# Eighteen of the 22 gate/up pairs of each FFN as seven block products of 256 tokens

## The chip, the cores and the metric

One core of a Trainium2 chip. The metric is the device time of one execution in microseconds; the kernel before is given as the median of three runs. The trace is one profiled execution of it.

## The reference

Two transformer blocks over 512 tokens of width 1024, in float32. The first has two layers: attention (windowed, then a neighbourhood one, both beside an attention over 256 memory tokens) and an FFN; the second is a recurrence (RWKV) beside a convolution, and an FFN. All three FFNs have the same form, and only they change:

```python
h = rms_norm(x, norm_ffn_pre[i])
gu = jnp.einsum('bsd,df->bsf', h, w_gu[i])
f = jnp.einsum('bsf,fd->bsd', jax.nn.silu(gu[..., :D_FF]) * gu[..., D_FF:], w_down[i])
x = x + rms_norm(f, norm_ffn_post[i])
```

D_FF is 2816: 22 blocks of 128. The matrix of gate and up is 1024 x 5632, down is 2816 x 1024.

## The kernel before, in words

Activations lie transposed in SBUF, features on partitions, 512 tokens along the free axis. A weight matrix comes in **panels**: 1024 input features (8 chunks of 128) by 128 output features, 512 KB. Each float32 operand is split into a high part (rounded, of type fp32r) and a low part, the rest; a product is three matmuls, high x high, low x high, high x low (`three`, L2372 to L2374).

A panel goes through four engines. SP loads it into one of three slots of `raw` (L800) when POOL has made the low part of the panel three before it. ACT writes the high part into one of four `w_hi` tiles (L1026, in `split_hi`), POOL subtracts it from `raw` and writes the low part into `w_lo` (L835, in `split_lo`), PE takes both. Each of these lists is written in the order of the panels; the engines are held together by counting semaphores (`used`: panels that PE has done, `hi_done`, `lo_done`, `loaded`), so the order of work on an engine is the order of its code.

An FFN has 22 **pairs** f, a gate panel and an up panel. PE makes each as a group of 24 matmuls of 512 tokens into one of four PSUM banks. DVE multiplies the gate bank by the scale of each token (`spread_s`, L1772), ACT takes SiLU (L1199), DVE scales the up bank (L1778) and multiplies (L1782) into `hid`; ACT and DVE split `hid` into `hid_hi` (L1204) and `hid_lo` (L1766), one pair behind. Then down sums over the 22 blocks. The scale of a token is known late: before the FFN, `joint_in_halves` adds the residual, DVE adds up squares (L1663), PE sums them, ACT takes a root, DVE the reciprocal (L1582), PE turns and spreads it (L2331, inside the fourth group of the FFN), DVE copies it to `spread_s` (L1632).

```python
if raw_before[p] is not None:
    sp.wait_ge(lo_done, raw_before[p] + 1)
...
sp.dma_start(dst, pan.src).then_inc(loaded[raw_slot[p]], 16)
```

## Time and profile before

| | |
|---|---|
| median of three runs | 2337.39 us (2334.93 to 2341.15) |
| span of the profiled execution | 2331.0 us |
| median less that span | 6.4 us |
| PE busy | 2232.4 us (96%), 14692 matmuls |
| DVE, ACT, POOL busy | 1015.4 (44%), 885.3 (38%), 1024.3 (44%) us |
| DMA | 209.88 MB, mean 90 GB/s |
| mean granted clock of TensorE | 0.986 |

The profile has no separate wall time for that execution; its span, from the first instruction to the last, stands for it. Busy shares are means over all stages. The span has three FFNs; their gate/up parts lie at about 253 to 495, 867 to 1109 and 1953 to 2197 us. What a change there is worth is read from these stretches.

### The profile page before, as it was taken

The numbers are of one execution on the slowest core, as the hardware profiler recorded it, in microseconds if no ns is written. First come the engines' busy times: TensorE is split into PE (matmuls) and PEld (weight loads), VectorE is DVE, ScalarE is ACT, GpSimd is POOL, SyncE is SP. The second block draws the span as 40 slices with busy tenths as digits, with TensorE's granted clock in tenths as the row PEclk, the third lists the DMA queues.
The fourth block names the chain that finished last, engine by engine and source line by source line (L and its number), as shares of the span: only waits on it lengthen the run. The fifth ranks groups of instructions, "written<-read, shape, count | busy, mean of one in ns | idle before, by whom it ended". The sixth has DMA issues, their size and how long they took to land.

```text
span 2331.0 us, 36126 instructions
## 1 busy us (share of the span) xinstructions
PE 2232.4 (96%) x14692; PEld 1838.9 (79%) x14692; DVE 1015.4 (44%) x1655; ACT 885.3 (38%) x1506; POOL 1024.3 (44%) x605
## 2 busy tenths in 40 slices
PE   7999999999999999999998999999968999999998
PEld 6867888888986688888886888867757778888888
DVE  6264522211346654222116798726674455322212
ACT  5264532322424654323225222353535445322322
POOL 4423544444543155444446444433430465444443
PEclk9999999999999999999999999999989999999999
DMA  6601343333352023333333333332201432333332
GB/s 176 150 25 37 90 118 93 98 101 100 79 127 73 2 64 100 100 93 95 107 86 109 103 100 93 111 100 78 82 3 40 146 84 79 109 97 93 94 99 70
DMA packets 386295, 209.88 MB, mean 90 GB/s; under 512 B 36927, under 2 KB 378663, under 8 KB 385875
## 3 DMA queue, kind: packets, MB, share of 16 engines
q1 hardware_dynamic: 383011, 196.68, 29.7%
q0 software_dynamic: 2448, 9.70, 1.1%
q8 instruction: 119, 1.95, 0.3%
q10 hardware_dynamic: 672, 1.18, 0.1%
q14 instruction: 45, 0.37, 0.1%
HBM read 196.65 MB, written 12.41 MB: 90 GB/s over the span
## 4 chain that ended last, share of the span: by engine, by line
PE 81%; issue 7%; POOL 6%; DVE 4%; ACT 2%; DMA 0%; ACTq 0%; POOLq 0%; DVEq 0%
PE ps L2372 23%; PE ps L2374 23%; PE ps L2373 23%; POOL w_lo L835 3%; PE ps L2582 2%; PE ps L2567 2%; PE ps L2557 2%; POOL x_res L902 1%; PE ps L2545 1%; POOL u_b L932 0%; PE ps L2952 0%; PE ps L2835 0%; PE ps L2946 0%; PE ps L2445 0%; POOL scratch_z L943 0%
## 5 line engine op out<-in xcount | busy, mean ns | idle before, releaser
L835 POOL TENSOR_TENSOR w_lo<-raw,w_hi 128x1024 fp32r<-128x1024 f32 (+2 forms) x344 | 822.8, 2396 | 886.4 <-ACT w_hi L1026 881.4
L2372 PE MATMUL ps<-h_hi,w_hi 128*128 128x512 f32 (+1 forms) x2112 | 816.6, 387 | 22.2 <-DVE h_lo L1714 4.5
L2373 PE MATMUL ps<-h_hi,w_lo 128*128 128x512 f32 (+1 forms) x2112 | 804.7, 381 | 0.0
L2374 PE MATMUL ps<-h_lo,w_hi 128*128 128x512 f32 (+1 forms) x2112 | 804.6, 381 | 0.0
L1026 ACT ACTIVATE w_hi<-raw 128x1024 fp32r<-128x1024 f32 (+1 forms) x344 | 358.1, 1042 | 1111.9 <-PE ps L2374 1100.1
L2372 PEld LDWEIGHTS ps<-h_hi,w_hi 128*128 128x128 f32 x2112 | 399.0, 189 | 114.9 <-issue 32.6
L2374 PEld LDWEIGHTS ps<-h_lo,w_hi 128*128 128x128 f32 x2112 | 399.1, 189 | 76.6
L2373 PEld LDWEIGHTS ps<-h_hi,w_lo 128*128 128x128 f32 x2112 | 399.4, 189 | 74.8 <-issue 1.2
L2372 PE MATMUL ps<-hid_hi,w_hi 128*128 128x512 f32 (+1 forms) x616 | 221.8, 360 | 0.0
L2374 PE MATMUL ps<-hid_lo,w_hi 128*128 128x512 f32 (+1 forms) x616 | 220.9, 359 | 0.0
L2373 PE MATMUL ps<-hid_hi,w_lo 128*128 128x512 f32 (+1 forms) x616 | 220.9, 359 | 0.0
L1993 DVE SCALAR_TENSOR_TENSOR ps<-u_w,vecs,ps 128x511 f32<-128x511 f32 (+28 forms) x232 | 151.9, 734 | 0.0
L1778 DVE TENSOR_TENSOR hid<-ps,spread_s 128x512 f32<-128x512 f32 x66 | 45.6, 691 | 242.6 <-PE ps L2374 242.6
L1772 DVE TENSOR_TENSOR silu<-ps,spread_s 128x512 f32<-128x512 f32 x66 | 45.6, 691 | 229.4 <-PE ps L2374 229.3
L1596 DVE TENSOR_TENSOR h_sq<-h_sq 128x512 f32<-128x512 f32 x16 | 36.1, 2254 | 248.3 <-ACT h_sq L1131 157.0
L2373 PEld LDWEIGHTS ps<-hid_hi,w_lo 128*128 128x128 f32 x616 | 116.4, 189 | 17.2
L2372 PEld LDWEIGHTS ps<-hid_hi,w_hi 128*128 128x128 f32 x616 | 116.3, 189 | 17.2
L2374 PEld LDWEIGHTS ps<-hid_lo,w_hi 128*128 128x128 f32 x616 | 116.3, 189 | 17.1
L872 POOL TENSOR_TENSOR h_lo<-o_raw,h_hi 128x512 fp32r<-128x512 f32 x16 | 20.4, 1275 | 88.6 <-ACT h_hi L1241 88.6
L1261 ACT ACTIVATE score<-score,row_max 128x257 f32<-128x257 f32 (+3 forms) x96 | 49.5, 517 | 20.0 <-DVE row_max L1827 18.4
L1204 ACT ACTIVATE hid_hi<-hid 128x512 fp32r<-128x512 f32 x66 | 41.8, 633 | 34.9 <-DVE hid L1782 34.9
L1766 DVE TENSOR_TENSOR hid_lo<-hid,hid_hi 128x512 fp32r<-128x512 f32 x66 | 53.8, 815 | 2.9 <-ACT hid_hi L1204 2.6
(360 smaller groups left out, 2457.8 us busy)
## 6 DMA issues: line engine op xcount, KB each, us to landing
raw<-in_w_gu SPq DMA_DIRECT2D x88, 512.0 KB, 3.7
raw<-in_w_in SPq DMA_DIRECT2D x56, 512.0 KB, 3.7
raw<-in_w_down SPq DMA_DIRECT2D x32, 448.0 KB, 3.5
raw<-in_ffn_w_gate SPq DMA_DIRECT2D x22, 512.0 KB, 3.7
raw<-in_ffn_w_up SPq DMA_DIRECT2D x22, 512.0 KB, 3.7
raw<-in_w_in_b SPq DMA_DIRECT2D x20, 512.0 KB, 3.7
raw<-in_w_down SPq DMA_DIRECT2D x16, 512.0 KB, 3.7
raw<-in_w_out SPq DMA_DIRECT2D x16, 512.0 KB, 3.8
```

Of the source, the lines that this page charges most:

```text
L835: nc.gpsimd.tensor_tensor(lo[:, k0:, :], src[:, k0:, :], hi[:, k0:, :].bitcast(f32), ALU.subtract).then_inc(lo_done, 1)
L1026: nc.scalar.activation(w_hi[split_slot[p]][:, k0:pan.kc, :], raw[:, raw_slot[p], k0:pan.kc, :], ACT.Copy).then_inc(hi_done, 1)
L1261: nc.scalar.activation(score[:, b, 0:w], score[:, b, 0:w], ACT.Exp, scale=-1.0, bias=row_max[:, b:b + 1], accum_out=total).then_inc(sg["ex ...
L1766: nc.vector.tensor_tensor(hid_lo[:, f, :], hid[:, f % 2, :], hid_hi[:, f, :].bitcast(f32), ALU.subtract).then_inc(sg["hid_lo_ready"], 1)
L1772: nc.vector.tensor_tensor(silu[:, f % 2, :], ps[:, g % 4, :], spread_s[:, :], ALU.mult).then_inc(bank_free[g % 4], 1)
L1993: nc.vector.scalar_tensor_tensor(u_kk[:, c, s:TOK] if last else acc[:, s:TOK], u_w[:, c, 0:TOK - s], tap(TAPS - 1 - s, c), acc[:, s:TOK], ...
L2372: nc.tensor.matmul(bank, wh[:, k, :], ah[:, part], start=first, stop=False)
L2373: nc.tensor.matmul(bank, wl[:, k, :], ah[:, part], start=False, stop=False)
L2374: return nc.tensor.matmul(bank, wh[:, k, :], al[:, part], start=False, stop=end)
L2557: nc.tensor.matmul(ps[:, i % 4, 0:u["w"]], u["q"], u["k"], start=True, stop=True).then_inc(sg["s_done"], 1)
L2567: last = nc.tensor.transpose(ps[0:m, 4 + k % 2, j * P:(j + 1) * P], score[:, k % SCORE_BUFFERS, off:off + m], ident[:, :])
L2582: ins = nc.tensor.matmul(ps[side(e), 6 + tile % 2, blk * P:(blk + 1) * P], v, pT[0:m, (k + e) % PT_BUFFERS, j * P:(j + 1) * P], start=(j = ...
```

## The change

Pairs 0, 1, 2 and 21 of each FFN stay as they were (`CLASSIC`); the other 18 (`SEVEN`) are computed by another formula. Take a pair as a 2 x 2 matrix of blocks: gate or up by first or second half of the 1024 input features; and the activations as 2 x 2: half of the features by half of the tokens (256). The product of two such matrices takes eight block products; the Strassen-Winograd form takes seven, of sums of blocks:

- four **weight sums** of a pair, 128 x 512 each (`w_sum`, two sets): DVE, `w_sums`. The high parts of the seven blocks come from ACT (`high_part`), the low parts of six from POOL (`low_parts`), the low part of the seventh, A22 (up panel, second half), from DVE (`low_of_a22`).
- four **token sums** (`t_sum`, of 4 x 256), once an FFN: DVE, `gated_sums`, from copies that ACT makes (`later_left`); split into `t_hi` (ACT) and `t_lo` (two on DVE, two on POOL).
- PE makes the products A11, A12, S2, S1, S3, S4, A22 in this order, 12 matmuls of 256 tokens each, into three banks of one of two sets. Some are added up in their bank; between, ACT copies a bank to `kept` (three times a pair) and DVE adds `kept` to a bank (C11, C22, C12).

The `w_hi` and `w_lo` tiles are handed out in halves, eight for the seven blocks of a pair. `hid` now holds all 22 blocks, and its high and low parts are made after the last of the 18 pairs, because `t_hi` and `t_lo` lie where `hid_hi` goes. Elsewhere a few semaphores are merged into others.

The diff, cut to its core, in the order SP (before it loads panel p; q is the panel that had the slot), POOL, ACT (a pair p; p + 2 is the next), DVE, PE:

```diff
+A11, A12, S2, S1, S3, S4, A22 = range(7)
...
+                q = raw_before[p]
+                if q in seven_at:
+                    sp.wait_ge(lo_done, low_counts[place_of[q, A12]])
+                    sp.wait_ge(sg["w_by_dve"], dve_weights[seven_at[q], 3])
+                elif q is not None and q - 1 in seven_at:
+                    sp.wait_ge(sg["w_by_dve"], dve_weights[seven_at[q - 1], "low"])
...
+            def low_parts(p):
+                for j in range(PRODUCTS):
+                    if j == A22:
+                        continue
...
+                    pool.wait_ge(hi_done, place_of[p, j] + 1)
+                    pool.wait_ge(used, split_after[p, j])
+                    nc.gpsimd.tensor_tensor(split_of(w_lo, p, j), src, split_of(w_hi, p, j).bitcast(f32), ALU.subtract
+                                            ).then_inc(lo_done, 1)
...
+                    for j in range(PRODUCTS):
+                        if j == A11:
+                            keep(0, p, j, x, C11)
+                        if j == S2:
+                            keep(1, p, j, x, C12)
+                        if j == S1:
+                            keep(2, p, j, z, C22)
+                        if j == A22:
+                            gated_to(act, s, GATE)
+                            silu_of(f)
+                        if f != SEVEN[-1]:
+                            high_part(p + 2, j)
...
             def ffn(post, version, gain, tag):
-                prenorm_late(post, version, gain)
+                joint_in_halves(post, version, gain)
+                gated_sums(no, post[0], gain)
+                rstd()
+                keep_spread()
...
+                def w_sums(p, pair):
...
+                    if pair == 0:
+                        nc.vector.scalar_tensor_tensor(to[0], raw_half(p + 1, 0), -1.0, raw_half(p + 1, 1), ALU.mult, ALU.subtract
+                                                       ).then_inc(sg["w_by_dve"], 1)
+                        dve.wait_ge(sg["w_by_dve"], dve_weights[s, 0])
+                        nc.vector.scalar_tensor_tensor(to[1], to[0], -1.0, raw_half(p, 0), ALU.mult, ALU.subtract
+                                                       ).then_inc(sg["w_by_dve"], 1)
+                    else:
+                        nc.vector.tensor_tensor(to[2], raw_half(p, 0), raw_half(p + 1, 0), ALU.subtract).then_inc(sg["w_by_dve"], 1)
+                        dve.wait_ge(sg["w_by_dve"], dve_weights[s, 1])
+                        nc.vector.tensor_tensor(to[3], raw_half(p, 1), to[1], ALU.subtract).then_inc(sg["w_by_dve"], 1)
...
+                for f in SEVEN:
+                    if f != SEVEN[0]:
+                        gated(f - 1)
+                    if f != SEVEN[-1]:
+                        w_sums(p + 2, 0)
...
+                    nc.vector.tensor_tensor(g[:, 0:HALF], ps[:, y, 0:HALF], kept[:, 0, :], ALU.add).then_inc(sg["gated"], 1)
+                    if f != SEVEN[-1]:
+                        w_sums(p + 2, 1)
+                    low_of_a22(p)
...
+                    nc.vector.tensor_tensor(hid[:, f, HALF:TOK], ps[:, x, 0:HALF], kept[:, 2, :], ALU.add).then_inc(sg["gated"], 1)
...
+                    nc.vector.tensor_tensor(g[:, HALF:TOK], ps[:, z, 0:HALF], kept[:, 1, :], ALU.add).then_inc(sg["gated"], 1)
+                    gated_to(dve, s, C12)
+                    nc.vector.tensor_tensor(g, g, spread_s[:, :], ALU.mult).then_inc(sg["gated"], 1)
...
+                    for j in range(PRODUCTS):
...
+                        if j == A22:
+                            gated_to(pe, s, C22)
+                        pe.wait_ge(hi_done, place_of[p, j] + 1)
+                        if j == A22:
+                            pe.wait_ge(sg["w_by_dve"], dve_weights[s, "low"])
+                        else:
+                            pe.wait_ge(lo_done, low_counts[place_of[p, j]])
...
+                        for k in range(4):
...
+                            nc.tensor.matmul(bank, wh[:, k, :], ah, start=fresh and k == 0, stop=False, skip_group_check=True)
+                            nc.tensor.matmul(bank, wl[:, k, :], ah, start=False, stop=False, skip_group_check=True)
+                            last = nc.tensor.matmul(bank, wh[:, k, :], al, start=False, stop=k == 3, skip_group_check=True)
```

Two places in the order of DVE. First, one pair in the middle of an FFN; before (the last two pairs of the first FFN, so that its end is seen):

```order
L1772 TENSOR_TENSOR silu<-ps,spread_s 128x512 [waits panel_used]
L1766 TENSOR_TENSOR hid_lo<-hid,hid_hi 128x512 [waits hid_hi_ready]
L1778 TENSOR_TENSOR hid<-ps,spread_s 128x512 [waits panel_used]
L1782 TENSOR_TENSOR hid<-hid,silu 128x512 [waits silu_ready,bank_free3]
L1766 TENSOR_TENSOR hid_lo<-hid,hid_hi 128x512 [waits hid_hi_ready]
```

and in the changed kernel from the scaling of one pair's gate to that of the next (`raw` three slots, `w_sum` the sums of the pair after, `kept` ACT's copies, `w_lo` here A22's):

```order
L2083 TENSOR_TENSOR silu<-silu,spread_s 128x512 [waits gated]
L2044 TENSOR_TENSOR silu<-silu,spread_s 128x512 [waits silu_ready]
L2047 TENSOR_TENSOR hid<-ps,silu 128x256 [waits gated,panel_used]
L2048 TENSOR_TENSOR hid<-hid,silu 128x256
L2023 SCALAR_TENSOR_TENSOR w_sum<-raw 128x512 [waits raw_loaded3,w_lo_ready]
L2026 SCALAR_TENSOR_TENSOR w_sum<-w_sum,raw 128x512 [waits raw_loaded2,w_by_dve]
L2072 TENSOR_TENSOR silu<-ps,kept 128x256 [waits kept,panel_used]
L2029 TENSOR_TENSOR w_sum<-raw 128x512 [waits raw_loaded3,raw_loaded2,w_lo_ready]
L2031 TENSOR_TENSOR w_sum<-raw,w_sum 128x512 [waits raw_loaded2,w_by_dve]
L2036 TENSOR_TENSOR w_lo_72<-raw,w_hi_70 128x512 [waits raw_loaded1,panel_used,w_hi_ready]
L2078 TENSOR_TENSOR hid<-ps,kept 128x256 [waits kept,panel_used]
L2081 TENSOR_TENSOR silu<-ps,kept 128x256 [waits kept,panel_used]
```

Four rows a pair have become twelve. The first four finish the pair before (L2048 writes its second 256 tokens), the five rows that write `w_sum` or `w_lo` stand in one run with one addition (L2072) between them, and each begins with a wait for a raw slot or for an earlier sum.

Second, the start of an FFN, between the sums of squares and the first gate; before:

```order
L1663 TENSOR_TENSOR ps<-pre_sq,ps 128x512 [waits pre_sq,dve_own] x5
L1663 TENSOR_TENSOR pre_sq<-pre_sq,ps 128x512 [waits pre_sq,dve_own]
L1582 RECIPROCAL tok_stat<-tok_stat 128x4 [waits std_ready]
L1632 COPY spread_s<-ps 128x512 [waits spread_done]
L1772 TENSOR_TENSOR silu<-ps,spread_s 128x512 [waits panel_used,r_copied]
L1778 TENSOR_TENSOR hid<-ps,spread_s 128x512 [waits panel_used]
L1782 TENSOR_TENSOR hid<-hid,silu 128x512 [waits silu_ready,bank_free1]
```

and in the changed kernel:

```order
L1856 TENSOR_TENSOR pre_sq<-pre_sq,ps 128x512 [waits pre_sq,dve_own]
L1963 SCALAR_TENSOR_TENSOR t_sum<-x_res,vecs,later_left 128x256 [waits t_by_act] x4
L1967 SCALAR_TENSOR_TENSOR t_sum<-x_res,vecs,t_sum 128x256 [waits t_steps]
L1967 SCALAR_TENSOR_TENSOR t_sum<-x_res,vecs,t_sum 128x256 x3
L1970 SCALAR_TENSOR_TENSOR t_sum<-x_res,vecs,later_left 128x256 x4
L1974 SCALAR_TENSOR_TENSOR t_sum<-x_res,vecs,t_sum 128x256 [waits t_steps]
L1974 SCALAR_TENSOR_TENSOR t_sum<-x_res,vecs,t_sum 128x256 x3
L1775 RECIPROCAL tok_stat<-tok_stat 128x4 [waits std_ready]
L1825 COPY spread_s<-ps 128x512 [waits spread_done]
L1999 TENSOR_TENSOR silu<-ps,spread_s 128x512 [waits panel_used,r_copied]
L1988 TENSOR_TENSOR t_lo<-t_sum,t_hi 128x1024 [waits t_steps,t_by_act] x2
```

Sixteen operations of 256 tokens now stand ahead of the reciprocal (L1582, now L1775), and two low parts of 1024 elements between the first gate and the first up.

## Rows read from the trace of the kernel before

**Rows 1.** the page, part 4: shares of the chain that ended last, by engine.
```profile
PE 81%; issue 7%; POOL 6%; DVE 4%; ACT 2%; DMA 0%; ACTq 0%; POOLq 0%; DVEq 0%
```

**Rows 2.** stage table: busy us of PE, PEld, DVE, ACT, POOL; clock; DMA share; GB/s.
```profile
300.00:400.00 100.00, 100.00 (x443) 82.84 (x442) 24.70 (x37) 30.40 (x38) 46.19 (x19) 1.00 0.35 101
```

**Rows 3.** timeline of PE, the same stretch: first and last of 20 (start us, us).
```profile
399.65 0.39 PE L2372 MATMUL ps<-h_hi,w_hi 128*128 128x512 f32 x1
...
403.95 0.39 PE L2373 MATMUL ps<-h_hi,w_lo 128*128 128x512 f32 x1
```

**Rows 4.** timeline of DVE, one pair there; in brackets idle time before, and its releaser.
```profile
331.85 0.69 DVE L1778 TENSOR_TENSOR hid<-ps,spread_s 128x512 f32<-128x512 f32 x1 [4.15 <-PE ps L2374]
...
342.73 0.69 DVE L1778 TENSOR_TENSOR hid<-ps,spread_s 128x512 f32<-128x512 f32 x1 [4.15 <-PE ps L2374]
```

**Rows 5.** timeline of PE, second half of the last down product: first and last of 28.
```profile
2299.76 0.28 PE L2372 MATMUL ps<-hid_hi,w_hi 128*128 128x256 f32 x1
...
2302.99 0.28 PE L2372 MATMUL ps<-hid_hi,w_hi 128*128 128x256 f32 x1
```

**Rows 6.** timeline of POOL, the pair of rows 4.
```profile
338.42 2.40 POOL L835 TENSOR_TENSOR w_lo<-raw,w_hi 128x1024 fp32r<-128x1024 f32 x1 [2.91 <-ACT w_hi L1026]
```

**Rows 7.** groups by form: line, engine, operation, tiles, shapes, count | busy us, mean ns.
```profile
L1204 ACT ACTIVATE hid_hi<-hid 128x512 fp32r<-128x512 f32 x66 | 41.8, 633 | 34.9 <-DVE hid L1782 34.9
...
L1708 DVE SCALAR_TENSOR_TENSOR mix_out<-mix_out,vecs,ps 128x256 f32<-128x256 f32 x32 | 14.8, 472 | 4.4 <-PE ps L2457 4.4
...
L1227 ACT ACTIVATE pT<-ps 128x256 f32<-128x256 f32 x28 | 10.6, 377 | 9.5 <-PE ps L2567 9.3
...
L835 POOL TENSOR_TENSOR w_lo<-raw,w_hi 128x512 fp32r<-128x512 f32 x6 | 7.8, 1292 | 5.6 <-ACT w_hi L1026 5.6
```

**Rows 8.** timeline of POOL, the merge after the recurrence.
```profile
1885.89 2.85 POOL L835 TENSOR_TENSOR w_lo<-raw,w_hi 128x1024 fp32r<-128x1024 f32 x1
...
1890.42 1.74 POOL L986 TENSOR_TENSOR u_b<-u_b,u_w 128x512 f32<-128x512 f32 x1
1892.12 2.83 POOL L835 TENSOR_TENSOR w_lo<-raw,w_hi 128x1024 fp32r<-128x1024 f32 x1
```

**Rows 9.** timeline of DVE, the same stretch.
```profile
1886.41 2.89 DVE L2225 TENSOR_TENSOR m_lo<-u_rkk,m_hi 128x512 fp32r<-128x512 f32 x1
1889.22 0.68 DVE L2264 TENSOR_TENSOR u_rkk<-ps,u_rkk 128x512 f32<-128x512 f32 x1
...
1890.93 1.78 DVE L2225 TENSOR_TENSOR m_lo<-u_rkk,m_hi 128x512 fp32r<-128x512 f32 x1
```

**Rows 10.** loads of panels: KB each, median us to landing; all, then two single ones.
```profile
raw<-in_w_gu SPq DMA_DIRECT2D x88, 512.0 KB, 3.7
...
raw<-in_w_gu SPq DMA_DIRECT2D x1, 512.0 KB, 4.5
...
raw<-in_w_gu SPq DMA_DIRECT2D x1, 512.0 KB, 5.1
```

**Rows 11.** timeline of SP: issues of the two single loads of rows 10.
```profile
269.19 0.60 SPq L800 DMA_DIRECT2D raw<-in_w_gu  x1
...
270.84 0.60 SPq L800 DMA_DIRECT2D raw<-in_w_gu  x1
```

**Rows 12.** stage table: the highest DMA rate of a stretch.
```profile
1255.00:1260.00 5.00, 5.00 (x30) 4.32 (x29) 0.18 (x1) 1.21 (x2) 3.51 (x4) 1.00 0.87 305
```

**Rows 13.** timeline of DVE, start of the first FFN.
```profile
266.80 0.69 DVE L1663 TENSOR_TENSOR pre_sq<-pre_sq,ps 128x512 f32<-128x512 f32 x1
271.21 0.18 DVE L1582 RECIPROCAL tok_stat<-tok_stat 128x4 f32<-128x4 f32 x1 [3.71 <-ACT tok_stat L1081]
```

**Rows 14.** timeline of PE there: the transposes of the token scales.
```profile
273.60 1.05 PE L2331 MATMUL ps<-ident,tok_stat 128*128 128x128 f32 x8
```

**Rows 15.** stage table: before and in a fall of the clock.
```profile
1533.00:1536.90 3.90, 1.73 (x8) 0.72 (x6) 3.29 (x5) 3.40 (x4) 1.66 (x2) 1.00 0.56 180
1536.90:1543.70 6.80, 6.80 (x20) 5.54 (x20) 0.18 (x1) 0.26 (x1) 1.25 (x1) 0.50 0.28 83
```

More of the change, by code:

```diff
@@ L45 @@
 BS, NB = 16, 4
+HALF = TOK // 2
+CLASSIC = (0, 1, 2, KF - 1)
+SEVEN = tuple(f for f in range(KF) if f not in CLASSIC)
+A11, A12, S2, S1, S3, S4, A22 = range(7)
+SUM_OF = {S1: 0, S2: 1, S3: 2, S4: 3}
+T_OF = {S1: 0, S2: 1, S3: 2, A22: 3}
 def constants():
@@ L476, in build @@
         raw_before = [before(raw_slot, p) for p in range(len(panels))]
-        split_before = [before(split_slot, p) for p in range(len(panels))]
         loaded_at, count = [], [0] * 4
@@ new lines, in hid_high @@
+                def hid_high(f):
+                    act.wait_ge(sg["hid_ready"], n["hid"] + f + 1)
+                    nc.scalar.activation(hid_hi[:, f, :], hid[:, f, :], ACT.Copy).then_inc(sg["hid_hi_ready"], 1)
+                for i in range(4):
+                    act.wait_ge(sg["t_steps"], 18 * no + 4 * (i + 1))
+                    k = (T_OF[S1], T_OF[S2], T_OF[S3], T_OF[A22])[i]
+                    nc.scalar.activation(t_hi[:, k, :, :], t_sum[:, k, :, :], ACT.Copy).then_inc(sg["t_by_act"], 1)
@@ new lines, in ffn @@
+                first = l.p0 + 2 * SEVEN[0]
+                ahead = {2: (A11, A12), 3: (S2, S1), 4: (S3, S4), 5: (A22,)}
+                for i in range(6):
+                    split_hi(min(l.p0 + i + 3, first))
+                    act.wait_ge(used, upto(l.p0 + i + 1))
+                    if i % 2 == 0:
+                        freed(act, l.g0 + i)
+                        silu_of(i // 2)
+                    split_hi(min(l.p0 + i + 4, first))
+                    for j in ahead.get(i, ()):
+                        high_part(first, j)
@@ L1205, in ffn @@
+                act.wait_ge(used, place_of[l.p0 + 2 * SEVEN[-1], A22] + 1)
+                split_hi(l.p1 + 1)
+                for f in range(6):
+                    hid_high(f)
+                split_hi(l.p1 + 2)
+                freed(act, l.g0 + 6)
+                silu_of(KF - 1)
+                for f in range(6, KF):
+                    hid_high(f)
+                n["hid"] += KF
                 if tag == "2":
```

389 lines of the change are left out of this document (308 added, 81 removed).

## The prediction, made before the changed kernel had run

> **What bounds the kernel now.** I read the page first: 81% of the chain that ended last lies on PE [rows 1]. The stage table says the same of the FFN alone: in a stretch of gate/up work PE is busy for all of 100 us at the full clock, while DVE, ACT and POOL are busy for 25, 30 and 46 us of them [rows 2]. So a gate/up pair costs what its matmuls cost. In the PE timeline 20 starts of 512-token matmuls lie between 399.65 and 403.95 us, 0.226 us apart [rows 3]; 48 of them are 10.87 us, and DVE's row for the up half comes back every 10.88 us (331.85, 342.73) [rows 4]. That is the price of a pair today, and 54 of the 66 pairs are changed.
>
> **PE's part of the change.** A changed pair needs 7 products of 4 chunks with 3 matmuls each, 84 matmuls of 256 tokens, where it had 48 of 512. Tokens streamed fall by an eighth. But 256-token matmuls exist in this trace: 28 starts between 2299.76 and 2302.99 us are 0.1196 us apart, more than half of 0.226 [rows 5]. So 84 x 0.1196 = 10.05 us, and PE gains 0.83 us a pair, 45 us over 54 pairs, if nothing else makes it wait.
>
> **What the other engines get for it, per pair.** POOL had two low parts of 1024 elements (2.40 us [rows 6]), 4.8 us. Now it has six of 512; the nearest row is the form 128x512 at 1.29 us [rows 7], so 7.75 us. ACT gets seven high parts and a SiLU at about 0.63 us and three copies out of PSUM at 0.38 [rows 7]: 6.2 us, under 10.05. DVE had four operations of 0.69 us [rows 4]. It now has twelve: four weight sums, A22's low part and the two scalings of the gate, all 128x512 with both inputs in SBUF (7 x 0.69 = 4.8 us); one such of 256 (at most 0.47); and four of 256 that read PSUM at about 0.47 [rows 7] (1.9). That is 7.2 us, which alone would fit in 10.05.
>
> **The wait that the sums don't show.** DVE and POOL don't run these operations side by side. Around 1886 us, DVE's two-SBUF subtraction takes 2.89 us instead of 0.69 and ends 0.56 us after POOL's operation that began at 1885.89 and took 2.85; the next, at 1890.93, takes 1.78 and ends 0.55 us after POOL's operation of 1890.42 (1.74 us). An operation that reads PSUM (1889.22) takes its 0.68 us in the middle of a POOL operation [rows 8, 9]. POOL in turn takes 1.74 us where 512 elements cost it 1.29 alone: a DVE operation between costs it 0.45. With both always ready they take turns, 1.70 us a turn (1890.42, 1892.12 [rows 8]). A pair of before has two DVE operations with two SBUF inputs (the product into hid and hid's low part) beside two POOL operations, and PE's rows show no wait from it. The change makes that eight beside six.
>
> **The loop that this wait sits in.** There are three raw slots for panels, so both panels of pair s+2 replace the up panel of pair s and the gate panel of s+1. SP's wait for the first is the DVE low part of A22 of pair s, and the second is queued behind it. The weight sums of s+2 need the up panel, the second load. And DVE's order is fixed: four sums of s+2 with one PSUM addition between, then A22's low part of s+1, which frees the slots for s+3. So one turn is: release, two loads, four sums, one addition, one low part; PE needs that low part for its last product, and cannot run ahead of it.
> - Loads: one lands 3.7 us after its issue [rows 10]. For two on each other's heels the nearest rows are the issues at 269.19 and 270.84, which land after 4.5 and 5.1 us, 2.25 us apart [rows 10, 11]: 3.7 + 2.25 = 5.95 at most. At the highest rate in a window, 305 GB/s at 0.87 of the queues' time [rows 12], 512 KB take 1.5 us: 5.2 at least. I take 5.7, nearer the measured pair. DVE has about 4 us of its own work in that time (two additions, two scalings around a SiLU, two products), so the load ends last.
> - DVE after the landing, free of POOL: 5 x 0.69 + 0.47 = 3.9 us. With all five behind a POOL turn: 5 x 1.70 + 0.47 = 9.0. Between: POOL then has the low parts of A11 and A12 of s+2, whose panel landed first, and, once ACT has made their high parts from the finished sums, those of S2 and S1. So the first sum waits for what is left of one (0.8 in all), the second takes a turn (1.7), the addition is free (0.47), the third sum runs while ACT is still at work (0.69), the fourth and the low part take a turn each (1.7, 1.7): 7.05.
>
> Sum 5.7 + 7.05 = 12.75 us a turn, against 10.88: PE stands still for 2.7 us of it. Bounds: 10.05 (PE; the loop at its least is 5.2 + 3.9 = 9.1, under it) and 5.95 + 9.0 = 14.95.
>
> **Start and end of an FFN.** Sixteen subtractions and additions of 256 tokens for the four token sums stand before the reciprocal that begins the token scales. DVE was free at 267.5 us, the reciprocal came at 271.21, and PE reached its transposes of the scales at 273.60 [rows 13, 14]. Sixteen at 0.47 [rows 7] are 7.5 us, so 275.0 us free of POOL, and 277.5 if two of POOL's low parts of 1024, which are due just then, are met: PE waits 1.4 to 4 us; I take 4 an FFN, 12 in all, because the order puts them side by side. The other t work (ACT's four high parts, two low parts each on DVE and POOL) lies beside three unchanged pairs of 10.88 us and costs nothing; without that cover it would be some 5 us on POOL. At the end 22 high and 22 low parts of hid come in one run, 22 x 0.69 = 15 us on DVE; the last unchanged pair (10.9) and the first group of down (22 x 0.68 = 15) cover it, and PE takes them in order, so nothing; with a POOL turn for the few panels made there, at most 3 us an FFN.
>
> **Sum.** Of 18 pairs in an FFN 16 close such a turn and two don't wait for a load: 48 x (12.75 - 10.88) = +90; 6 x (10.05 - 10.88) = -5; three starts +12. Together +97 us on the span of 2331.0, so 2428; the median of the runs shown stands 6.4 us above that span, and I carry the same +97 to it: 2434.
>
> **Rivals.**
> - PE stays the bound (faster). If POOL is done with its low parts when DVE's sums come, a turn is 5.7 + 3.9 = 9.6, under 10.05, and the change gives 54 x 0.83 = 45 less 12: about 2304. For it: POOL's low parts sum to 7.75 us and could end early. Against: the panel that the sums wait for is also what POOL's next low parts wait for, so both start together. It is decided by one number: at a turn of 10.73 gain and starts cancel, which is 1.1 us of waiting for POOL in a turn, less than one full wait. Chance 0.12; a turn close to 10.73, which is no change, has 0.04 more.
> - The port alone, with loads early enough: POOL kept going through six low parts and eight DVE interruptions, 6 x 1.29 + 7 x 0.45 + 0.2 = 11.1 us a pair, 54 x 0.22 + 12: about 2361. For it: the loads may be hidden if the two overlap well. Against: DVE's order above. Chance 0.08. If instead POOL lost DVE's whole 0.69, it would be 6 x 1.29 + 7 x 0.69 + 0.47 = 13.0 and 2464; chance 0.04. The Trainium skill, SBUF — State Buffer, section "SBUF: two separate sides", states the second: the pair of ports that the two share is an exclusive lock for a whole instruction when DVE has two SBUF inputs and GpSimd reads SBUF. By that rule the pair costs 13.0; the trace agrees that one waits for the other, but POOL loses 0.45 and not 0.69, so the trace decides for 11.1.
> - PE's clock falls in the gaps. After 3.9 us in which PE was busy for 1.73, the granted clock is 0.50, half of 2.4 GHz, for 6.8 us [rows 15]. PE does 3.4 us of work less in such a stretch; 2.7 of them vanish in the time that it waits anyway, and 0.7 a turn are left, 48 x 0.7 = 34: about 2468. For it: a gap of 2.7 us in each turn. Against: the gap of a turn follows some ten microseconds of unbroken work, and this is one row. Chance 0.2.
>
> **Numbers.** The forecast as summed has 0.52, so slower in all 0.84 (0.52 + 0.08 + 0.04 + 0.2), no change 0.04, faster 0.12. What a measurement of this kernel can tell from no change is about 0.3%, 7 us. The range goes from 2350 (5.2 us for the loads and two waits of about 1 us: 11.1 a turn, 2355) to 2510 (turns near 14.3, or 13.5 with the clock's loss); it leaves out the faster case and the turns beyond 14.3.
>
> **What would show it.** Right: the first weight sum of a pair waits on DVE for the raw load; the fourth sum and A22's low part take about 1.7 us and not 0.69; POOL's low parts 1.29 to 1.75; A22's first matmul has an idle time of 2 to 3 us before it; DVE's rows come back every 12 to 13.5 us. The step on the loads is wrong if the sums find their panel landed; the step on the port is wrong if the sums' mean is under 0.9 us. The whole is wrong if pairs come back every 10.1 us.

## The result, and the profile after

The changed kernel takes 2502.19 us (median of 4 runs, 2499.32 to 2503.38) beside 2338.89 us for the kernel before on the same chip (4 runs, 2334.93 to 2341.15): ratio 1.0697, 95% interval 1.0681 to 1.0714. It is slower by 163 us. The forecast was 2434, its range 2350 to 2510: sign and mechanism held, the middle was 68 us low.

In the profiled execution the span goes from 2331.0 to 2499.5 us, +168.5. The page of the changed kernel, shares of the chain that ended last, and the stage table of the same 100 us as [rows 2]:

```profile
PE 50%; issue 16%; DVE 13%; DMA 10%; POOL 7%; ACT 3%; SPq 1%; DVEq 0%; ACTq 0%; POOLq 0%
...
300.00:400.00 100.00, 83.53 (x637) 81.23 (x635) 78.10 (x89) 41.63 (x84) 70.23 (x46) 0.95 0.29 82
```

PE's 81% of the chain [rows 1] has become 50%, and DVE and DMA, 4% and 0% before, carry 23%. In the stage PE is no longer busy for 100 us of 100 but for 83.5; DVE goes from 24.7 to 78.1, POOL from 46.2 to 70.2.

One turn of the loop, on DVE (timeline of the changed kernel; start, duration, line, in brackets the idle time before and its releaser):

```profile
374.56 1.76 DVE L2036 TENSOR_TENSOR w_lo<-raw,w_hi 128x512 fp32r<-128x512 f32 x1
376.24 0.41 DVE L2078 TENSOR_TENSOR hid<-ps,kept 128x256 f32<-128x256 f32 x1
376.58 0.41 DVE L2081 TENSOR_TENSOR silu<-ps,kept 128x256 f32<-128x256 f32 x1
377.02 0.99 DVE L2083 TENSOR_TENSOR silu<-silu,spread_s 128x512 f32<-128x512 f32 x1
378.70 1.01 DVE L2044 TENSOR_TENSOR silu<-silu,spread_s 128x512 f32<-128x512 f32 x1 [0.70 <-ACT silu L1343]
...
380.16 0.41 DVE L2048 TENSOR_TENSOR hid<-hid,silu 128x256 f32<-128x256 f32 x1
382.21 0.77 DVE L2023 SCALAR_TENSOR_TENSOR w_sum<-raw 128x512 f32<-128x512 f32 x1 [1.63 <-DMA raw<-in_w_gu]
383.01 1.67 DVE L2026 SCALAR_TENSOR_TENSOR w_sum<-w_sum,raw 128x512 f32<-128x512 f32 x1
384.60 0.41 DVE L2072 TENSOR_TENSOR silu<-ps,kept 128x256 f32<-128x256 f32 x1
384.93 0.68 DVE L2029 TENSOR_TENSOR w_sum<-raw 128x512 f32<-128x512 f32 x1
385.53 1.78 DVE L2031 TENSOR_TENSOR w_sum<-raw,w_sum 128x512 f32<-128x512 f32 x1
387.23 1.75 DVE L2036 TENSOR_TENSOR w_lo<-raw,w_hi 128x512 fp32r<-128x512 f32 x1
388.90 0.41 DVE L2078 TENSOR_TENSOR hid<-ps,kept 128x256 f32<-128x256 f32 x1
```

From the end of one A22 low part (L2036) to the end of the next, taken at the start of the addition behind it (376.24 and 388.90), are 12.66 us where a pair took 10.88 [rows 4]. Of them 5.97 lie between that low part, which frees the slots, and the first weight sum; DVE's own work there is done by 380.6, and the bracket names the load. The other 6.69 are the four sums, an addition and the low part, and three of those five take 1.67 to 1.78 us. That is the turn as summed in the prediction (5.7 + 7.05 = 12.75). The mean of the 48 turns that close on a load is longer, 13.14.

The two loads of that turn on SP, and what SP waits for with such loads; PE's wait for the same turn, and all PE's waits of the kind (waits: engine, line, waited for: us in total, times, longest):

```profile
376.35 0.37 SPq L897 DMA_DIRECT2D raw<-in_w_gu  x1
376.81 0.53 SPq L897 DMA_DIRECT2D raw<-in_w_gu  x1
...
SPq L897 <- DVE w_lo L2036: 609.8, 52, 13.3
...
389.37 0.39 PE L2970 MATMUL ps<-t_hi,w_hi 128*128 128x256 f32 x1 [2.00 <-DVE hid L2078]
...
PE ps L2970 <- DVE hid L2078: 92.8, 50, 2.0
```

The mean price of DVE's operations over all 54 pairs (groups by form: busy us, mean ns, idle time before):

```profile
L2031 DVE TENSOR_TENSOR w_sum<-raw,w_sum 128x512 f32<-128x512 f32 x54 | 96.0, 1778 | 0.0
L2036 DVE TENSOR_TENSOR w_lo<-raw,w_hi 128x512 fp32r<-128x512 f32 x54 | 91.5, 1694 | 0.0
L2026 DVE SCALAR_TENSOR_TENSOR w_sum<-w_sum,raw 128x512 f32<-128x512 f32 x54 | 89.3, 1654 | 1.9
...
L2029 DVE TENSOR_TENSOR w_sum<-raw 128x512 f32<-128x512 f32 x54 | 49.6, 918 | 0.0
L2023 DVE SCALAR_TENSOR_TENSOR w_sum<-raw 128x512 f32<-128x512 f32 x54 | 48.7, 901 | 86.6 <-DMA raw<-in_w_gu 59.8 <-DMA raw<-in_ffn_w_up 26.7
```

The step on the port is told right by the first three (1.65 to 1.78, not 0.69) and the step on the loads by the last row's idle time.

Where the 168.5 us lie, by PE's first and last matmul of each part (the same three places in each FFN):

| part | first FFN | second | third | sum | forecast |
|---|---|---|---|---|---|
| 18 pairs, against 18 x 10.88 | +37.8 | +38.1 | +33.5 | +109.4 | +85 |
| start: the pairs before them | +8.3 | +11.5 | +9.6 | +29.4 | +12 |
| end: down | +8.2 | +8.5 | +7.7 | +24.4 | 0 (at most 9) |
| the rest of the program | | | | +5.3 | 0 |

For the first FFN: the changed pairs run from 297.0 to 530.6 us, 233.6 less 195.8; the part ahead of them 94.1 us against 85.8 (292.5 us of unchanged stretch less 19 pairs); down 131.7 against 123.5. So two thirds is the turn, and a third is at the start and the end of an FFN, where I had 12. The rows of these two places in the changed kernel, PE first, then ACT at the end:

```profile
277.04 0.38 PE L2640 MATMUL ps<-ident,tok_stat 128*128 128x128 f32 x1 [2.71 <-DVE tok_stat L1775]
...
290.12 0.77 PE L2681 MATMUL ps<-h_hi,w_hi 128*128 128x512 f32 x1 [3.73 <-POOL w_lo L951]
...
557.41 0.77 PE L2681 MATMUL ps<-hid_hi,w_hi 128*128 128x512 f32 x1 [4.83 <-issue]
...
543.69 8.43 ACT L1353 ACTIVATE hid_hi<-hid 128x512 fp32r<-128x512 f32 x16
552.03 2.72 ACT L1151 ACTIVATE w_hi<-raw 128x896 fp32r<-128x896 f32 x3
```

At the start PE waits twice: for the reciprocal (2.71 us; 5.7 in the second FFN), which I had, and for the low part of the sixth panel, which I had not. At the end PE reaches the third panel of down 4.83 us before it is there: its high part stands on ACT behind sixteen conversions of `hid`. That is not all of it. ACT's high part starts at 552.03 and takes 0.93 us, so it ends only 0.4 us after PE began to wait (557.41 less 4.83); the rest is the panel's low part on POOL, beside the last hidden low parts of DVE. That row, and the mean of its form in the kernel before:

```profile
553.04 4.27 POOL L951 TENSOR_TENSOR w_lo<-raw,w_hi 128x896 fp32r<-128x896 f32 x1 [12.88 <-ACT w_hi L1151]
...
L835 POOL TENSOR_TENSOR w_lo<-raw,w_hi 128x896 fp32r<-128x896 f32 x48 | 102.9, 2143 | 157.9 <-ACT w_hi L1026 157.9
```

So about 2.1 of the 4.83 us are stretch on POOL; the same 4.27 to 4.28 us stand in all three FFNs.

And the clock, which showed no fall in the FFNs before (stage tables of the changed kernel: inside a pair, and at the end):

```profile
402.20:405.60 3.40, 3.40 (x19) 3.40 (x18) 2.60 (x4) 1.15 (x2) 2.07 (x2) 0.51 0.85 249
555.90:562.70 6.80, 5.29 (x13) 4.16 (x14) 0.00 (x0) 0.00 (x0) 5.79 (x3) 0.50 0.48 141
```

Seven falls like the first, to half of 2.4 GHz for about 3.4 us each, lie among the 18 pairs of the first FFN, 20 among the 54 of all three.

### The profile page after: what moved, and what is told of

Read it like the earlier page. It is cut to its first block, busy times and chain, and to the rows that moved or that the text cites. A ratio compares the mean times of both kernels' runs of the same rounds, so it can differ in the third digit from the quotient of the medians.

```text
span 2499.5 us, 42651 instructions
## 1 busy us (share of the span) xinstructions
PE 2265.7 (91%) x16636; PEld 1948.0 (78%) x16636; DVE 1514.4 (61%) x2195; ACT 1055.2 (42%) x1962; POOL 1291.6 (52%) x827
## 3 DMA queue, kind: packets, MB, share of 16 engines
q10 hardware_dynamic: 672, 1.18, 0.1%
## 4 chain that ended last, share of the span: by engine, by line
PE 50%; issue 16%; DVE 13%; DMA 10%; POOL 7%; ACT 3%; SPq 1%; DVEq 0%; ACTq 0%; POOLq 0%
PE ps L2681 13%; PE ps L2682 12%; PE ps L2683 12%; DMA raw<-in_w_gu 7%; POOL w_lo L951 4%; DVE w_lo L2036 4%; DMA raw<-in_ffn_w_up 3%; DVE w_sum L2023 2%; DVE w_sum L2029 2%; PE ps L2891 1%; PE ps L2876 1%; PE ps L2866 1%; POOL x_res L1018 1%; PE ps L2970 1%; SPq L897 1%
## 5 line engine op out<-in xcount | busy, mean ns | idle before, releaser
L951 POOL TENSOR_TENSOR w_lo<-raw,w_hi 128x1024 fp32r<-128x1024 f32 (+1 forms) x236 | 561.1, 2384 | 586.8 <-ACT w_hi L1151 559.5
L2681 PE MATMUL ps<-h_hi,w_hi 128*128 128x512 f32 (+1 forms) x1248 | 484.7, 388 | 29.9 <-POOL w_lo L951 12.2
L2682 PE MATMUL ps<-h_hi,w_lo 128*128 128x512 f32 (+1 forms) x1248 | 471.6, 378 | 0.0
L2683 PE MATMUL ps<-h_lo,w_hi 128*128 128x512 f32 (+1 forms) x1248 | 471.1, 377 | 0.0
L924 POOL TENSOR_TENSOR w_lo<-w_sum,w_hi 128x512 fp32r<-128x512 f32 x216 | 348.1, 1640 | 51.7 <-ACT w_hi L1166 51.7
L2970 PE MATMUL ps<-t_hi,w_hi 128*128 128x256 f32 x864 | 254.4, 294 | 92.8 <-DVE hid L2078 92.8
L2972 PE MATMUL ps<-t_lo,w_hi 128*128 128x256 f32 x864 | 250.2, 290 | 0.0
L2971 PE MATMUL ps<-t_hi,w_lo 128*128 128x256 f32 x864 | 249.6, 289 | 0.0
L2970 PE MATMUL ps<-h_hi,w_hi 128*128 128x256 f32 x648 | 196.2, 303 | 10.6 <-ACT kept L1349 10.0
L2971 PE MATMUL ps<-h_hi,w_lo 128*128 128x256 f32 x648 | 191.7, 296 | 0.0
```

Of the source, the lines that this page charges most:

```text
L924: nc.gpsimd.tensor_tensor(split_of(w_lo, p, j), src, split_of(w_hi, p, j).bitcast(f32), ALU.subtract).then_inc(lo_done, 1)
L951: nc.gpsimd.tensor_tensor(lo[:, k0:, :], src[:, k0:, :], hi[:, k0:, :].bitcast(f32), ALU.subtract).then_inc(lo_done, 1)
L2681: nc.tensor.matmul(bank, wh[:, k, :], ah[:, part], start=first, stop=False)
L2682: nc.tensor.matmul(bank, wl[:, k, :], ah[:, part], start=False, stop=False)
L2683: return nc.tensor.matmul(bank, wh[:, k, :], al[:, part], start=False, stop=end)
L2970: nc.tensor.matmul(bank, wh[:, k, :], ah, start=fresh and k == 0, stop=False, skip_group_check=True)
```

## The experiments

Twelve kernels ran, each beside the kernel before on the same chip. The name of each run is in its heading; "turn" is the distance of one pair's S1 addition (L2078) to the next, over 51 of them in all; 48 leave out the last of each FFN, which brings no new weight sums.

**1. e1_no_port: no sum reads two SBUF operands.**

```diff
-nc.vector.tensor_tensor(to[2], raw_half(p, 0), raw_half(p + 1, 0), ALU.subtract)
+nc.vector.tensor_tensor(to[2], raw_half(p, 0), from_psum(0) if steady else raw_half(p + 1, 0), ALU.subtract)
```

`steady` leaves out the first pair of an FFN; the other three sums have the same, and A22's low part reads PSUM in all 54 pairs. The banks hold other values than the weights, so this kernel tells of time only.

> Edit: in the steady pairs each of DVE's four weight sums and A22's low part reads one of its two operands from a PSUM bank that is idle there, so that no DVE operation of the turn reads both operands from SBUF while GpSimd subtracts; their number, order, sizes and waits stay (the wait for the loads too). The values of the sums of 51 pairs and of 54 low parts are other than the reference's. My theory (a turn is one load round trip of about 6.0 us from A22's low part to the first sum, plus 6.7 us of DVE work on the slot, of which about 3 us is stretch beside GpSimd): the DVE part falls to about 3.9 us, the turn to about 10 to 10.4 us, where TensorE's 84 x 0.1196 = 10.05 us bounds it, the falls of the clock inside the pairs go, and the total falls by 51 x (13.0 - 10.3) = about 135 us, to 2340 to 2390 us. Rival, the load alone sets the turn: the sums shrink but the loads come no earlier, turn above 12 us, total above 2460 us. Rival, halved clock is the main cost: only as far as the waits shrink, total 2460 us.

Measured: 2345.8 us, ratio 1.0031 (1.002 to 1.0043). Nearly every turn is 10.08 us. Groups of DVE in that run:

```profile
L2041 DVE TENSOR_TENSOR w_lo<-raw,ps 128x512 fp32r<-128x512 f32 x54 | 36.6, 678 | 0.0
...
L2027 DVE SCALAR_TENSOR_TENSOR w_sum<-raw,ps 128x512 f32<-128x512 f32 x51 | 34.8, 682 | 7.2 <-DMA raw<-in_w_gu 5.8 <-DMA raw<-in_ffn_w_up 1.3
L2036 DVE TENSOR_TENSOR w_sum<-raw,ps 128x512 f32<-128x512 f32 x51 | 34.6, 678 | 0.0
```

The same operations beside the same GpSimd work take 0.68 in place of up to 1.78 us, and PE's own 84 x 0.1196 = 10.05 [rows 5] is what is left. The stretch by the port is shown as a cause: without it PE does 18 pairs in 181.4 us instead of 233.6, as the prediction had it for "PE stays the bound". The total is still no better than before, because start and end cost what they did (down takes 130.7 us in the first FFN, 131.7 in the changed kernel).

**2. e2_low_first: A22's low part ahead of the next sums.**

```diff
                         gated(f - 1)
+                    low_of_a22(p)
                     if f != SEVEN[-1]:
                         w_sums(p + 2, 0)
...
-                    low_of_a22(p)
```

> Edit: DVE's loop computes A22's low part of a pair before the sums of the next pair instead of after them; nothing is added or taken away. My theory (the low part stands between the last reader of a raw buffer and the next two loads): the load of the gate panel then starts some 5 us earlier, only the load of the up panel is left in the ring (sums 5.3 us, its issue and landing 4.2 us, about 9.6 us), and the turn is set by DVE's own busy time of about 10.7 us or by TensorE's 10.05 us: turn 10.7 to 11.3 us, total about 2500 - 51 x 2 = 2400 us (2385 to 2420). Rival, contention at the shared port alone sets the turn (the loads are hidden): the same work in another order, turn 12.5 to 13, total 2480 to 2510 us. Rival, the clock: as far as the waits shrink.

Measured: 2425.33 us, ratio 1.0366 (1.035 to 1.0381): 77 us less than the changed kernel with the same operations, so the place of the low part in the ring was worth that. The total lies 5 us above the range, because the turn is 11.60 us (16 of 17 in each FFN within 0.02), a little over mine. DVE of that run is never idle but once:

```profile
382.25 1.78 DVE L2026 SCALAR_TENSOR_TENSOR w_sum<-raw 128x512 f32<-128x512 f32 x1
384.06 0.69 DVE L2029 SCALAR_TENSOR_TENSOR w_sum<-w_sum,raw 128x512 f32<-128x512 f32 x1
...
389.78 1.02 DVE L2047 TENSOR_TENSOR silu<-silu,spread_s 128x512 f32<-128x512 f32 x1 [0.70 <-ACT silu L1346]
```

The load wait is gone from the first sum, and the bound is DVE's own queue: 10.9 us of stretched work and 0.70 of waiting for SiLU. The stretch has moved: now the first sum takes 1.78 and the second 0.69.

**3. e3_keep_clock: dummy matmuls in the gap.**

```diff
                         if j == A22:
+                            for _ in range(12):
+                                nc.tensor.matmul(ps[:, l.g0 % 4, 0:HALF], h_hi[:, 0, 0:P], h_hi[:, 0, 0:HALF],
+                                                 start=True, stop=True, skip_group_check=True)
                             gated_to(pe, s, C22)
```

> Edit: 12 matmuls of 256 columns into an idle bank (1.44 us) just ahead of TensorE's wait for DVE before product A22, where it idles 2.0 us in the longest cases; nothing else. My theory: the turn stays set by the load and DVE (12.5 us), but the falls of the clock to 0.5 inside the pairs go, with the 0.5 us a turn that they cost on the mean: about 51 x 0.5 = 25 us less, 2470 to 2485 us, granted clock inside the seven-product stages 1.00. Rival, the clock's falls are most of the loss (the pairs would then run at TensorE's own 10.05 us): total below 2420 us. Rival, the falls lie in TensorE's slack and cost nothing: 2495 to 2505 us; where the added matmuls delay A22 they cost up to 51 x 0.7 = 36 us more.

Measured: 2490.66 us, ratio 1.0645 (1.0628 to 1.0663), 11.5 us less: half of what I expected, between two of the theories. One fall is left among the 54 pairs in place of 20, but the mean of the 51 turns goes only from 12.98 to 12.79 us, and the 18 pairs of the three FFNs together from 696.8 to 691.3. PE still waits 0.6 us behind the added matmuls in 47 turns, so they cost little themselves. Inside the pairs the falls lie mostly in time that PE has to spare. Another 5.7 us lie in down, where two of the three falls are 3.4 us long and not 6.8. One fall remains at each start and each end; what those cost this run doesn't tell.

**4. e4_down_early: the down panels' high parts between the hidden chunks.**

```diff
                 for f in range(6, KF):
                     hid_high(f)
+                    if f in (11, 16):
+                        split_hi(l.p1 + (3 if f == 11 else 4))
```

> Edit: ScalarE makes the high parts of the third and fourth panels of each FFN's last projection between the hidden chunks 11/12 and 16/17, and not after all 22. My theory (TensorE's idle 4.83 us before 557.41 us and the clock fall of 6.8 us beside it come from these high parts standing behind 16 conversions of hidden chunks): about 7 to 8 us less in each FFN, 21 to 24 us in all, 2476 to 2484 us. Rival, the wait is for GpSimd's low parts or for loads: no more than 2 us in each FFN, above 2494 us.

Measured: 2492.81 us, ratio 1.0657 (1.0642 to 1.0673), 9.4 us less, not 21 to 24. The wait for ACT went, and another came in its place: PE now waits for DVE's hidden low parts (3.1 us, longest 2.2). Twelve of them, in this run and in the changed kernel:

```profile
547.21 13.31 DVE L1995 TENSOR_TENSOR hid_lo<-hid,hid_hi 128x512 fp32r<-128x512 f32 x12
```
```profile
548.08 7.30 DVE L1993 TENSOR_TENSOR hid_lo<-hid,hid_hi 128x512 fp32r<-128x512 f32 x12
```

The panels that come earlier bring GpSimd's low parts beside them, and a hidden low part takes 1.1 us and not 0.61. My reading of the first wait was half of it (see the row of POOL above) and of the gain wrong: the port was in the first wait, and it is in the next.

**5. e5_start: the reciprocal earlier, t's low parts later.**

```diff
-                gated_sums(no, post[0], gain)
-                rstd()
+                gated_sums(no, post[0], gain, rstd)
...
                 classic_gate(0, 0)
-                t_low(S1, 1)
-                t_low(S2, 2)
                 classic_up(0, 1)
                 classic_gate(1, 2)
+                t_low(S1, 1)
+                t_low(S2, 2)
```

`gated_sums` calls `rstd` behind its first four sums.

> Edit: DVE takes the reciprocal of the token norm right after the four first sums of t instead of after all sixteen, and makes its two low parts of t (4.1 us) after the second gate's scaling instead of between the first gate's and the first up's. My theory (TensorE's 2.71 us before the transposes, 5.68 us in the second FFN, and its 3.7 us later wait for a low part both come from these two places in DVE's queue, with a clock fall behind them): about 6 us less in each FFN, 15 to 21 us in all, 2481 to 2487 us. Rival, the lateness only moves (DVE's work up to the first seven-product pair is the bound): no more than 2 us in each FFN, above 2495 us.

Measured: 2493.27 us, ratio 1.0673 (1.0642 to 1.0705), 8.9 us less: the first wait is gone (PE's part before the 18 pairs is 2.6, 2.6 and 4.1 us shorter), the second still takes 3.3 us, because the high part of the sixth panel stands on ACT behind the second SiLU. Half of the theory held.

**6. e6_half_loads: half the bytes.**

```diff
+                elif (p in seven_at or p - 1 in seven_at) and seven_at[p if p in seven_at else p - 1] % len(SEVEN):
+                    sp.dma_start(dst[:, 0:4, :], pan.src[:, 0:4, :]).then_inc(loaded[raw_slot[p]], 16)
```

> Edit: the two loads of each steady seven-product pair bring half of their rows (0.25 MB in place of 0.5 MB each); all waits, sums and products stay. The other half of the weights of those 51 pairs is stale. My theory (6.1 us of a turn, from A22's low part to the first sum, is the two loads): the gap falls by about 1.5 to 2.5 us, the turn to 10.9 to 11.8 us, total 2500 - 51 x 1.8 = about 2410 us (2375 to 2430). Rival, the gap is mostly a fixed latency of issue and completion: gap above 5.3 us, total above 2460 us. Rival, the loads are hidden and the shared port alone sets the turn: no change, 2490 to 2505 us.

Measured: 2447.9 us, ratio 1.0472 (1.0447 to 1.0497), 54 us less; a turn is 12.05 us and the gap 4.76 on the mean. It missed my total, and the reason is in the rows: DVE hardly waits for loads any more, and its own work fills the gap. What it gained there it lost in part to the port, as this run's groups show; DVE's part of the turn grows from 7.04 to 7.29 us.

```profile
L2031 DVE TENSOR_TENSOR w_sum<-raw 128x512 f32<-128x512 f32 x54 | 63.4, 1174 | 0.0
...
L2025 DVE SCALAR_TENSOR_TENSOR w_sum<-raw 128x512 f32<-128x512 f32 x54 | 53.3, 987 | 9.1 <-DMA raw<-in_w_gu 5.9 <-DMA raw<-in_ffn_w_up 3.2
```

The idle time falls from 86.6 to 9.1 us, the third sum grows from 0.92 to 1.17. So the load is in the ring (the rival "port alone" falls, as it did in 2), but the gap cannot go below the 4.2 us that DVE works there, and in seven of the 48 turns that work is itself stretched, to 6.5 us with no idle time.

**7. e11_copies_alone: one operand of the fourth sum and of A22's low part from PSUM, copied there by ACT; the order as in the change.**

```diff
+                            if j == A12:
+                                copy_half(p, p + 2, (l.g0 + 1) % 4, 3, "g1_copied")
+                            if j == A22:
+                                copy_half(p + 1, p + 3, l.g0 % 4, "low", "u1_copied")
```

> Edit: the changed kernel in its own order, and ScalarE's two copies to PSUM for the fourth sum and A22's low part, nothing else; the result is the reference's. My theory (a turn is the 6.1 us gap of the loads plus 7.04 us of DVE work on the ring, and the two parts add): the fourth sum and the low part give back 1.1 us each, turn 10.8 to 11.4 us, total 2500 - 51 x 2.0 = about 2400 us (2385 to 2420). Rival, the stretch moves to the three sums that stay in SBUF: turn 12 to 13 us, above 2445 us.

Measured: 2380.39 us, ratio 1.018 (1.016 to 1.0199), 122 us less, somewhat better than the range: over 48 turns the gap is 6.13 us and DVE's part 4.66, together 10.79. The two operations take 0.68 us as in run 1, and the others did not take over their stretch (the third sum is 0.78). Gap and DVE's part add, as the sum of the prediction says.

**8. e7_psum_copies: these copies and the order of run 2 together.**

> Edit: the low part of A22 comes first (as in the run with that order), and ScalarE copies two half panels of each steady pair into two idle PSUM banks, from which DVE reads one operand of the fourth sum and one of A22's low part; the result is the reference's. My theory (in that order DVE itself is the bound, 11.6 us a turn, of which the fourth sum and the low part are stretched by 1.1 us each beside GpSimd): these two shrink from 1.78 to 0.7 us, the turn goes to 10.1 to 10.6 us where TensorE bounds it, total 2425 - 51 x 1.25 = about 2360 us (2345 to 2375). Rival, the stretch moves to the sums that stay in SBUF: turn 11 to 11.6 us, 2400 to 2425 us. Rival, ScalarE's added 1.2 us a turn delays the high parts: turn above 11.6 us, above 2425 us.

Measured: 2365.08 us, ratio 1.0118 (1.0099 to 1.0137), inside the range; turns of 10.44 us.

**9. e8_all: run 8 with both repairs, start and end.** On run 8: the edit of run 5, that of run 4 in a like form, and four hidden chunks are split during the last of the 18 pairs.

> Edit: the order and the PSUM copies of the run before, the earlier reciprocal and later low parts of t at each FFN's start, and at its end the high parts of the third and fourth down panels between hidden chunks, with four hidden chunks (16 to 19) converted during the last seven-product pair. My theory (the three losses are separate: the turn, the start, the end): about 6 us at each start and 5 us at each end less than with the order and copies alone, 2360 - 33 = about 2327 us (2312 to 2345), near or below the kernel before. Rival, start and end only hand their waits on: within 10 us of the run with order and copies alone.

Measured: 2362.65 us, ratio 1.011 (1.0089 to 1.013): the rival. PE still waits 3.3 us at the start for the sixth panel and 4.8 at the end for hidden low parts, eight of which take 10.88 us beside GpSimd.

**10. e9_tuned: the waits of run 9 taken one by one.** ACT: the sixth panel's high part ahead of the second SiLU, one copy earlier; the end re-ordered on ACT, DVE and GpSimd, as the expectation lists.

```diff
-                    split_hi(min(l.p0 + i + 4, first))
+                    split_hi(min(l.p0 + i + (5 if i == 1 else 4), first))
...
+                    if p in after_hidden:
+                        pool.wait_ge(sg["hid_lo_ready"], after_hidden[p])
```

> Edit: the run with all edits, and on top of it: ScalarE's copy of the up half moves from the end of a turn to behind the high part of the fourth sum; the high part of the sixth classic panel goes ahead of the second SiLU; at the FFN's end the last gate is scaled before the low parts of the hidden chunks, the third down panel's high part is made after hidden chunk 8, and GpSimd's low part of the fourth down panel waits until the hidden low parts are nearly done. My theory: three waits of TensorE in the run with all edits go, each by its own rows: 0.36 us a turn behind ScalarE's copy (51 x 0.36 = 18 us), 3.3 us and the clock fall behind it at each FFN's start (about 15 us), and 4.8 us and a clock fall at each end, caused by hidden low parts stretched from 0.61 to 1.36 us beside GpSimd (about 12 to 20 us): 2362 - 48 = about 2315 us (2300 to 2335), under the kernel before. Rival, the bound passes to DVE or GpSimd at each place (the turn stays at 10.4 us, the waits come back elsewhere): above 2345 us, not faster than the kernel before.

Measured: 2337.01 us (11 runs), ratio 0.9986 (0.9975 to 0.9997). Start and end are repaired for the most part: against the changed kernel the start is 7.0, 6.2 and 8.3 us shorter, down 7.2, 7.6 and 6.7, so 43 of the 54 us lost there were order alone. But not all of the 43 are kept: from first to last matmul the 18 pairs of the three FFNs take 574.0 us together, where run 9 took 564.2. PE comes earlier to the first of them and waits there for ACT's copy, 2.0 us in the first FFN:

```profile
295.78 0.39 PE L3006 MATMUL ps<-t_hi,w_hi 128*128 128x256 f32 x1 [2.02 <-ACT kept L1366]
```

The turn did not move from 10.44: my reading of ACT's copy was wrong.

**11 and 12. e10_keep_first, e12_low_in_wait: what holds 10.44?**

```diff
                             keep(1, p, j, x, C12)
-                        if j == S1:
-                            keep(2, p, j, z, C22)
+                            keep(2, p, S1, z, C22)
```

> Edit: the tuned run, and ScalarE copies the result of product S1 out before it makes the high part of the next pair's second sum, not behind it. My theory (the turn stays at 10.44 us because TensorE stands 0.36 us ahead of product S4, whose bank the copy frees, and the copy stands behind a high part that waits 1.6 us for DVE's second sum): the turn falls to 10.08 us, TensorE's own work, and the total by 51 x 0.36 = 18 us, to about 2319 us (2312 to 2326), 0.8% under the kernel before. Rival, the ring through DVE's sums and GpSimd's low parts (6.0 + 3.2 + 1.3 us a turn) holds 10.44 us by itself: within 4 us of the tuned run, 2333 to 2341 us.

Measured: 2335.53 us (12 runs), ratio 0.999 (0.9979 to 1.0001), turns of 10.44 as before: the rival. PE's 0.3 us a turn stands behind DVE's addition now and not behind ACT's copy. The scaling of the gate that follows on DVE, in run 10 and in this one:

```profile
L2120 DVE TENSOR_TENSOR silu<-silu,spread_s 128x512 f32<-128x512 f32 x54 | 41.5, 768 | 1.9
```
```profile
L2119 DVE TENSOR_TENSOR silu<-silu,spread_s 128x512 f32<-128x512 f32 x54 | 83.4, 1544 | 1.9
```

In run 10 DVE waited 0.86 us a turn for PE shortly before it; that wait is gone, and the scaling takes 0.78 us more. Run 12, on top of it, puts the low part into DVE's one idle place:

```diff
+                    low_of_a22(p)
                     if f != SEVEN[0]:
                         gated(f - 1)
-                    low_of_a22(p)
```

> Edit: on top of the run before last, DVE makes A22's low part of the next pair while it waits 0.70 us for the SiLU, ahead of the last scaling, and ScalarE makes the high part that it needs ahead of the SiLU. My theory (what holds 10.44 us is DVE's own queue: it idles in no other place of the turn than the 0.70 us behind the SiLU, and TensorE waits 0.3 us for DVE's addition of S1): DVE's turn shrinks by about 0.6 us to 9.8 us, TensorE's 10.08 us becomes the bound, total 51 x 0.36 = 18 us less, about 2318 us (2310 to 2325). Rival, the low part is stretched there to 1.7 us or the SiLU comes later by the high part's 0.6 us, and the gain is used up: within 5 us of 2336 us.

Measured: 2336.0 us (12 runs), ratio 0.9997 (0.9986 to 1.0007), turns of 10.44. The first sum in the run before and in this one:

```profile
381.17 1.18 DVE L2056 SCALAR_TENSOR_TENSOR w_sum<-raw 128x512 f32<-128x512 f32 x1
```
```profile
378.67 1.00 DVE L2080 TENSOR_TENSOR silu<-silu,spread_s 128x512 f32<-128x512 f32 x1
...
381.04 1.78 DVE L2059 SCALAR_TENSOR_TENSOR w_sum<-raw 128x512 f32<-128x512 f32 x1
```

The idle time is filled, and the first sum is 0.6 us longer for it (0.53 on the mean of 54). Twice, then, time that DVE gained came back as stretch, and the turn stayed. My reading is that DVE and GpSimd, taking turns, set 10.44, and not the place of any one operation that I moved; no run shows that by itself. What would bring it to PE's 10.08 stays open; run 1 reaches it, by taking the last two-SBUF sums away, but computes something else. No version of mine is faster than the kernel before by more than can be told.

## Why the prediction was right, and where it was off

- **PE's part** (10.05 us a pair): right; run 1 shows 10.08.
- **The port**: right. DVE's part of a turn was forecast at 7.05 and is 7.04 on the mean of 48 turns. GpSimd's low parts take 1.64 and 1.56 us, between the bounds of 1.29 and 1.75. Run 1 takes the stretch away and with it the loss in the turn.
- **The loads**: the mechanism right, the size off. The gap is 6.10 us on the mean of 48 turns; I took 5.7 and called 5.95 the most it could be. It is 5.7 to 6.0 in 38 of them, but 6.4 to 8.8 in ten, the two longest the first two of the first FFN (in nine of the ten DVE waits for the load, in one its own work fills the gap); in one of these (503.37 us, gap 6.76) the two loads land after 5.6 us in the median and not 4.7. The most that two single rows allow is not the most of 48. That is 48 x 0.4 = 19 us.
- **The six pairs outside the turn** were to gain 5 us and cost 1: 6 us. The first pairs of an FFN run into the late start.
- **Start**: 4 us an FFN forecast, 9.8 measured, 17 us in all. The wait for the reciprocal was named and sized (1.4 to 4; 2.71 in the first FFN). The step that failed is "The other t work ... lies beside three unchanged pairs of 10.88 us and costs nothing": DVE's low parts of t (4.14 us for two) stand between the first gate and the first up, the second SiLU comes late, and ACT makes the sixth panel's high part behind it. I had counted busy time beside the cover and not what is queued behind each operation. Runs 5 and 10 show both waits.
- **End**: 0 forecast (at most 3 an FFN), 8.1 measured, 24 us. "PE takes them in order, so nothing" looked at the hidden chunks alone; the panels of down are in the same queue of ACT, behind sixteen of them, and the low part of the third then takes 4.27 us on POOL in place of 2.14. Behind that stood the port again (run 4). Run 10 gives back 21.5 of the 24.
- **The clock** was a rival at 34 us. It fell, but cost less: run 3 takes 19 of the 20 falls inside the pairs away and is 11.5 us faster in all, 5.5 of it between the first and last matmul of the pairs and 5.7 in down. The falls at start and end (one or two in each) no run takes away by themselves; their part is inside the terms above.
- **The rivals**: "PE stays the bound" and "the port alone" are excluded for the change as it is (runs 2, 6). The first is what run 1 gives. The sum of the second counted seven interruptions where its text says eight; with eight it would be 11.5 us a pair and about 2385, excluded as well.
- **The signs**: PE's wait before A22 was to be 2 to 3 us; it is 1.9 on the mean and at most 2.0, though a turn is 3.1 longer than PE's own 10.05: the half clock and ACT's copies take part of the rest. The turns were to be 12 to 13.5 us; 14 of the 48 are longer.

Together 19 + 6 + 17 + 24 + 5 for the rest = 71, the 168.5 less the 97 forecast. That the total lies in the range is in part luck: its upper end stood for turns of 13.5 to 14.3 us, and the turn was 13.14; 41 of the 71 us came from two places that the range did not reckon with.

## What to carry to other kernels

Work that moves from PE to DVE and GpSimd is priced by what it does to the ring in which a buffer is refilled: find the instruction that frees the buffer, and count from there. A free engine's queue still has an order: list what stands behind each long run of new instructions (here sixteen conversions at the end, two low parts of t at the start) before calling it covered. Where DVE and GpSimd both read SBUF, moving one operand of DVE's to PSUM can be worth a copy on ACT: two copies a pair gave 122 us here, and putting one operation earlier in DVE's list 77.
